# Four weight units in one transfer, and eight map units between out0 and ab

**Profile.** The page is one execution under the profiler, slowest core; times in us unless marked ns, Lnnn a source line. Parts: engine busy times, 40 slices in busy tenths (PEclk is TensorE's granted clock), DMA queues, the critical chain, the costliest instruction groups (busy, mean ns, idle before and its releaser), DMA issues.

```text
span 1221.2 us, 11951 instructions; the slowest of 8 cores (1216.0 to 1221.2 us)
## 1 busy us (share of the span) xinstructions
PE 1053.7 (86%) x5050; PEld 402.6 (33%) x5050; DVE 479.7 (39%) x764; ACT 102.0 (8%) x237; POOL 37.8 (3%) x68
## 2 busy tenths in 40 slices
PE   0377899898988999999999889989999999777766
PEld 0354564747521223333332211221212223232222
DVE  5767654645520222363221110140385686611002
ACT  0000010000000110101020100020101001014001
POOL 0000000000000000000000100020101011000001
PEclk9998899899998999999999999878889999999999
DMA  9999999999999999999999999999999999999995
GB/s 292 338 339 341 343 346 338 344 340 346 348 342 345 344 342 345 343 341 344 344 344 346 339 347 341 344 320 304 343 320 342 346 341 344 344 339 347 346 342 194
DMA packets 30135, 410.27 MB, mean 336 GB/s; under 512 B 3354, under 2 KB 3866, under 8 KB 5122
## 3 DMA queue, kind: packets, MB, share of 16 engines
q1 hardware_dynamic: 30082, 409.50, 98.1%
HBM read 408.21 MB, written 1.28 MB: 335 GB/s over the span
## 4 chain that ended last, share of the span: by engine, by line
DMA 52%; PE 44%; DVE 3%; issue 1%; ACT 0%; SPq 0%; DVEq 0%; ACTq 0%
DMA raw<-weights 52%; PE bank L450 31%; PE bank L547 5%; PE bank L506 2%; PE bank L550 2%; PE bank L638 1%; PE bank L470 1%; DVE acc L891 1%; DVE acc_odd L891 1%; PE bank L519 1%; PE bank L577 0%; PE bank L599 0%; PE bank L600 0%; DVE z L1043 0%; PE bank L587 0%
## 5 line engine op out<-in xcount | busy, mean ns | idle before, releaser
L450 PE MATMUL bank<-raw,h 128*64 128x512 f32 (+2 forms) x2560 | 486.7, 629 | 14.3 <-DMA raw<-weights 11.8
L450 PEld LDWEIGHTS bank<-raw,h 128*64 128x64 f32 (+2 forms) x2560 | 104.0, 122 | 340.1 <-issue 311.7
L891 DVE SCALAR_TENSOR_TENSOR acc<-raw,cond,acc 128x512 f32<-128x512 f32 x168 | 125.7, 748 | 213.3 <-DMA raw<-weights 213.2
L547 PE MATMUL bank<-h,raw 128*128 128x256 f32 x512 | 126.3, 409 | 28.1 <-DMA raw<-weights 28.1
L550 PE MATMUL bank<-raw,h 128*128 128x512 f32 x256 | 118.2, 615 | 16.4 <-DMA raw<-weights 16.4
L891 DVE SCALAR_TENSOR_TENSOR acc_odd<-raw,cond,acc_odd 128x512 f32<-128x512 f32 x168 | 125.4, 746 | 0.0
L547 PEld LDWEIGHTS bank<-h,raw 128*128 128x128 f32 x512 | 103.9, 206 | 50.1 <-DMA raw<-weights 34.3
L450 PE MATMUL bank<-raw,o 128*18 128x512 f32 (+1 forms) x512 | 101.2, 649 | 11.3 <-DMA raw<-weights 10.7
L1070 DVE TENSOR_TENSOR products<-u,cw 128x1612 f32<-128x1612 f32 x32 | 59.7, 1866 | 81.7 <-POOL u L1179 81.7
L506 PE MATMUL bank<-raw,uc 128*64 128x512 f32 x256 | 63.8, 641 | 24.7 <-DMA raw<-weights 24.6
L506 PE MATMUL bank<-raw,h 128*64 128x512 f32 x256 | 60.8, 614 | 17.7 <-DMA raw<-weights 17.7
(11 more groups left out here) (113 smaller groups left out, 418.1 us busy)
## 6 DMA issues: line engine op xcount, KB each, us to landing
raw<-weights SPq DMA_DIRECT2D x190, 2048.0 KB, 29.6
raw<-weights SPq DMA_DIRECT2D x3, 1024.0 KB, 10.9
cached<-cached SPq DMA_DIRECT2D x4, 640.0 KB, 29.7
x<-xT SPq DMA_DIRECT2D x2, 1024.0 KB, 30.6
raw<-weights SPq DMA_DIRECT2D x2, 512.0 KB, 31.3
cw<-conf_w SPq DMA_DIRECT2D x1, 496.0 KB, 32.7
new_k<-k_own SPq DMA_DIRECT2D x1, 416.0 KB, 32.3
new_v<-v_own SPq DMA_DIRECT2D x2, 208.0 KB
```

What stands on the lines that cost most here:

```text
L450: mm = pe.matmul(bank[a][side * i:side * i + hi - lo, 0:CHUNK], tokens[:, lo:hi], w[:, c, :], start=k == 0, stop=k == last)
L547: mm = pe.matmul(out[:, b * TL:(b + 1) * TL], w[:, t, at:at + P], h[:, kk, :], start=kk == 0 and b == 0, stop=kk == KD - 1 and b == 1)
L891: dve.scalar_tensor_tensor(to[:], w[:, t, :], cond[:, kk:kk + 1], to[:], ALU.mult, ALU.add)\
```

**Timings so far.**

| | us |
|---|---|
| time before, median of 3 runs (1225.45 to 1226.32) | 1225.85 |
| the profiled execution's own time | 1223.02 |
| its span on the slowest core (all cores: 1216.0 to 1221.2) | 1221.2 |
| PE busy (TensorE matmul) | 1053.7 (86%) |
| DVE busy (VectorE) | 479.7 (39%) |
| ACT busy (ScalarE) | 102.0 (8%) |
| first DMA queue, share of 16 engines | 98.1% |

**Computes.**

```python
def adaln(cond, w_ada, b_ada):
    m = jax.nn.silu(cond) @ w_ada + b_ada            # (2048) @ (2048, 6144)
    shift, scale, gate = jnp.split(m, 3, axis=-1)
    return shift, scale, gate

for l in range(DEPTH):                               # DEPTH = 2
    h = y * (1.0 + scale) + shift
    # l = 0: q,k,v,ga,bg,cg,xin,gb = split(h @ w_in_even, 8); attention, short conv, gates; out = [o_a, o_b] @ w_out_even
    # l = 1: a,b,g = split(h @ w_in_odd, 3); u = dwconv31(a * sigmoid(b)) + conv_b;
    #        out = (silu(layernorm(u)) * silu(g)) @ w_out_odd
    y = layernorm(ALPHA * y + gate * out, ln_g[l], ln_b[l])
```

**Patch.** Four units are one transfer, of 128 rows of 32 KB, into three places; the memory of the places is the same. The first transfer comes as one unit and then three; the last as three units, then one, whose second half follows by itself. The eight map units that stood among ab's units now stand in a row between out0 and ab, and TensorE computes them: the conditioning column is spread over 32 columns (`cond_wide`), four column groups of the array take one block each, ScalarE copies the bank, and four matmuls against a column of ones sum the partitions. VectorE no longer computes them beside the convolution.

```diff
-PAIR = 2
+PAIR = 4
 PITCH = PAIR * SLOT + P
-RAW = 6
+RAW = 3
...
-for _s in range(AB):
-    for _k in range(KD):
-        UNITS.append(("ab", _s, _k))
-        if (_s, _k) in MAP_IN_AB:
-            UNITS.append(MAP_IN_AB[_s, _k])
+UNITS += [("gap", FIRST_IN_GAP + i, u) for i in range(IN_GAP) for u in range(Q4)]
+UNITS += [("ab", _s, _k) for _s in range(AB) for _k in range(KD)]
...
+        cond_wide = placed(list(at), "cond_wide", [KD, T32])
...
-                    pieces = ((0, SLOT, first_unit), (SLOT, 2 * SLOT, whole))
+                    pieces = ((0, SLOT, first_unit), (SLOT, end, whole))
                 elif m == N_PAIRS - 1:
-                    pieces = ((0, SLOT, whole), (SLOT, SLOT + SLOT // 2, last_unit), (SLOT + SLOT // 2, 2 * SLOT, last_half))
+                    pieces = ((0, end - SLOT, whole), (end - SLOT, end - SLOT // 2, last_unit), (end - SLOT // 2, end, last_half))
...
+            def gap_unit(i, q):
+
+                w = unit(("gap", FIRST_IN_GAP + i, q), Q4)
+                for t in range(Q4):
+                    mm = pe.matmul(bank[i][T32 * t:T32 * (t + 1), 0:CHUNK], cond_wide[:, Q4 * q + t, :], w[:, t, :],
+                                   start=q == 0, stop=q == Q4 - 1)
+                mm.then_inc(unit_used, 1)
+
+            def sum_gap(i):
+
+                pe.wait_ge(gap_out, i + 1)
+                c = FIRST_IN_GAP + i
+                pe.wait_ge(mod_ready, c)
+                for b in range(Q4):
+                    mm = pe.matmul(bank[B_ADA][:, Q4 * c + b:Q4 * c + b + 1], stage[i][:, b * P:(b + 1) * P],
+                                   ones[:, 0:1], start=True, stop=True)
+                mm.then_inc(summed, 1)
+
             for b in range(Q4):
                 turn_wide("out0", 0, b)
+            pe.wait_ge(cond_wide_ready, 1)
             for g in range(QUADS):
+                gap_unit(0, g)
                 sums(0, "z", g, (z_ready, g + 1), B_S, QUADS)
             for g in range(QUADS):
+                gap_unit(1, g)
                 sums(0, "sq", g, (squared, g + 1), B_T, QUADS)
...
-                    if (s, k) == (2, 7):
-                        sum_map(FIRST_IN_AB)
+                    if s == 0 and k in (3, 7):
+                        sum_gap(k // Q4)
...
             squares(0)
+            for i in range(IN_GAP):
+                gap_bank(i)
             root(0)
...
-            for q in range(2):
-                map_unit(FIRST_IN_AB, q)
...
-                    i = c // Q4 + 2
-                    if i < Q4 * IN_AB:
-                        map_unit(FIRST_IN_AB + i // Q4, i % Q4)
-                    if i == 7:
-                        map_columns(FIRST_IN_AB)
-            map_columns(FIRST_IN_AB + 1)
-
```

More of the change, by code:

```diff
@@ L77 @@
 FIRST_CHUNKS = 2 * QUADS
-BESIDE_KV, BESIDE_WIDE, IN_AB = 10, 4, 2
+BESIDE_KV, BESIDE_WIDE, IN_GAP = 10, 4, 2
 FIRST_IN_SECTIONS = FIRST_CHUNKS + BESIDE_KV
-FIRST_IN_AB = FIRST_IN_SECTIONS + BESIDE_WIDE
+FIRST_IN_GAP = FIRST_IN_SECTIONS + BESIDE_WIDE
 O_ORDER = list(range(KD, KE)) + list(range(KD))
@@ L107 @@
 MAP_AT = {2 * Q4 * i + 2: ("ada", FIRST_IN_SECTIONS + i // Q4, i % Q4) for i in range(Q4 * BESIDE_WIDE)}
-MAP_IN_AB = {(i // 2, (6, 13)[i % 2]): ("ada", FIRST_IN_AB + i // Q4, i % Q4) for i in range(Q4 * IN_AB)}
 for _n in range(KD * len(SECTIONS)):
@@ L292, in program @@
         map_step, summed, mod_ready, x_kept = (sem(n) for n in ("map_step", "summed", "mod_ready", "x_kept"))
+        cond_wide_ready, gap_out = sem("cond_wide_ready"), sem("gap_out")
         h_ready = sem("h_ready")
@@ L379, in load @@
                 whole = unit_landed[m % RAW]
+                end = PAIR * SLOT
                 if m == 0:
-                    pieces = ((0, SLOT, first_unit), (SLOT, 2 * SLOT, whole))
+                    pieces = ((0, SLOT, first_unit), (SLOT, end, whole))
                 elif m == N_PAIRS - 1:
-                    pieces = ((0, SLOT, whole), (SLOT, SLOT + SLOT // 2, last_unit), (SLOT + SLOT // 2, 2 * SLOT, last_half))
+                    pieces = ((0, end - SLOT, whole), (end - SLOT, end - SLOT // 2, last_unit), (end - SLOT // 2, end, last_half))
                 else:
-                    pieces = ((0, 2 * SLOT, whole),)
+                    pieces = ((0, end, whole),)
                 for lo, hi, done in pieces:
@@ L444, in wide_unit @@
                             out_of_bank(pe, *before, a)
+                            if (name, s) == ("ab", 0) and a < IN_GAP:
+                                pe.wait_ge(gap_out, a + 1)
                         elif a == 0:
@@ L625, in _ @@
                 if k == KE - 2:
-                    sum_map(FIRST_IN_AB - 1)
+                    sum_map(FIRST_IN_GAP - 1)
                 wide_unit("out0", 0, k, o[:, O_ORDER[k], :], N0)
@@ L671, in _ @@
                         turn_pending()
-                    if n == 5:
-                        sum_map(FIRST_IN_AB + 1)
                     for at, quad in ((5, 5), (13, 6), (19, 7)):
@@ L785, in squares, with gap_bank @@
                        .then_inc(squared, 1)
+            def gap_bank(i):
+                used(act, ("gap", FIRST_IN_GAP + i, Q4 - 1))
+                act.activation(stage[i][:], bank[i][:, 0:CHUNK], ACT.Copy).then_inc(gap_out, 1)
             act.wait_ge(consts_ready, 1)
@@ L996, in _ @@
                         map_columns(c - 1)
-            map_columns(FIRST_IN_AB - 1)
+            dve.tensor_copy(cond_wide[:], over_tokens(cond[:], T32)).then_inc(cond_wide_ready, 1)
+            map_columns(FIRST_IN_GAP - 1)
             def residual(call, source, g):
@@ L1043, in scale @@
                 dve.tensor_tensor(z[:, q, :], z[:, q, :], over_blocks(rstd[:, 0:n], Q4), ALU.mult).then_inc(scaled, 1)
-            dve.wait_ge(mod_ready, FIRST_IN_AB)
+            dve.wait_ge(mod_ready, FIRST_IN_GAP)
             scale1, shift1 = mod[:, 4 * KD:5 * KD], mod[:, 3 * KD:4 * KD]
@@ L1063, in _, with gap_columns @@
             step(dve.memset(uc[:, :, OWN:NARROW], 0.0))
+            def gap_columns(i):
+                dve.wait_ge(summed, FIRST_IN_GAP + i + 1)
+                j = QUADS - IN_GAP + i
+                col = 5 * KD + Q4 * j
+                dve.scalar_tensor_tensor(mod[:, col:col + Q4], bank[B_ADA][:, Q4 * (FIRST_IN_GAP + i):Q4 * (FIRST_IN_GAP + i + 1)],
+                                         1.0 / T32, par_of("b_ada", col, Q4), ALU.mult, ALU.add).then_inc(mod_ready, 1)
+            for i in range(IN_GAP):
+                gap_columns(i)
             dve.wait_ge(conf_w_landed, 16)
@@ L1226 @@
             continue
-        if kind == "ada":
+        if kind in ("ada", "gap"):
             layer, section, j = CHUNKS[i]
```

**Predicted.** The weight stream, 343 GB/s in wide sections, sets the pace over most of the span. Minus 5.5 us at the pause plus 3 at the tail, about 3 less: 1223 us, between 1215 and 1231.

**Outcome.** New time over old: 1.0054, so slower.

| | us |
|---|---|
| time before, median of 16 runs | 1225.65 |
| time after, median of 16 runs (lowest 1224.77) | 1233.18 |
| ratio after to before, 95% interval | 1.0054 (1.0035 to 1.0072) |
| the profiled execution after | 1228.14 |
| its span on the slowest core (all cores: 1220.0 to 1226.3) | 1226.3 |

The change made the kernel slower, by 0.35 to 0.72%. The two medians are of all runs; the ratio leaves out three runs after and one before in which a whole die was disturbed.

A forecast was written before the change was run, and what follows sets the result against it.

The forecast's parts named there:

- The pause: Between out0 and ab: eight map units fill TensorE's pause, giving back 5 to 6 of about 7 us.
- The tail: At the last four units: three land in one piece, one unit later than the pair before; 3 us lost.
- The ring: At the head: VectorE falls up to 9 us behind, three places leave about 24 us (30 before); nothing charged.
- The way to the other side: In ab at clock 0.81: 28 us behind, stream stopped some 4 us, longer tail; about 1230 us; slower given 0.23.
- Rows of 32 KB: In the weight transfers: rows of 32 KB were credited with no gain.

**Why the prediction was wrong.**

It forecast 1223 us, faster at even odds; the kernel became 0.54% slower, about 6.6 us. The main cause: with four units (each 128 rows of 8 KB) in one transfer, all four become usable only at one moment, and at the end of the kernel TensorE pays for it. When units 376 to 379 land it has the last eight narrow units before it, 20.8 us of work on core 0, where before the change it had four when 380 and 381 landed, 9.2 us. From the last bytes of the weights to the end of the last unit the cores took 3.6 us on average before and 10.1 after. A kernel that kept transfers of two units and had only its last eight units wait in lumps (376 to 379 together, then 380 to 382) took 1.0056 of the time before (1.0043 to 1.0069); without these waits it took 0.9993. The changed kernel with each transfer issued as two halves, each with its own semaphore, took 0.9999 (0.9972 to 1.0026), and with every user waiting for both halves, on another chip, 1.0040 (1.0027 to 1.0053) of the kernel before.

The forecast was a sum of three terms: 5.5 us back in the pause between out0 and ab, 3 us lost at the tail, nothing for the coarser ring (three places of four units in memory where there were six of two). It makes 2.5 us less, which was rounded to 3. The first two terms were mis-sized, and together they turn the sign; the third was not nothing on some cores.

- **The pause: eight map units put into it give 5 to 6 us back.** This is the largest miss. The mechanism was right: the slowest core's stream went from 306 to 343 GB/s in 800 to 850 us. Its worth was read from one core. Before the change only cores 4 and 5 had the dip, at clock 0.77; the other six moved 333 to 345 GB/s and ended at 1216.0 to 1218.1 us, so mending the two could take at most 3.1 us off the 1221.2 of the slowest. With only the map units moved and computed on TensorE the kernel took 0.9993 (0.9973 to 1.0014), about 0.9 us back. With only the coarse ring all eight cores fell to 268 to 309 GB/s there and the kernel took 1.0169. The moved units pay for a hole that the coarse ring digs.
- **The tail: three units land together, one unit later than the pair that started the last chain, 3 us lost.** This step failed too. It took TensorE to be level with the stream when the last three land, and its clock to be full. The four units ahead of them have just landed in a lump as well, and a narrow unit with its sums takes up to 2.8 us, near the 3.06 us in which the stream brings one, so TensorE is still at them when the rest lands. At full clock that is 3.8 us, not far from the 3 forecast. What was priced at nothing is the clock: TensorE waits longer for a lump (4.5 us on core 0), its granted clock is 0.50 in 1192 to 1194 us, and the first two units take 5.35 us instead of 3.65. Before the change it fell at times as well, but on no core between the landing of units 380 and 381 and the end of the last unit. That makes 5.5 us on core 0, and on average over the cores, two of them at clock 0.81, the time behind the last bytes grew by 6.5 us.
- **The ring: three places of four units let the stream run on for 24 us before it stops, so nothing was charged.** Wrong where the granted clock had been 0.81 for some 50 us. In 250 to 350 us, while the units of K and V are worked off, the stream fell to 337 and 324 GB/s on core 0, 3.6 us, while a core of the kernel before at the same clock kept 343 and 345, and the kernel with the fine ring and only the map units moved kept 341 and 344. So the coarse ring holds the stream; whether by landing or by freeing in fours isn't shown, because no core of the kernel with halves met that clock there. Nor is it measured closely what this costs in the time of the whole kernel: with its last eight units landing in pairs the changed kernel took 1.0031 (1.0005 to 1.0057), so something is left when the tail is mended, but the interval is too wide to size it.
- **The way to the other side: ab falls 28 us behind at clock 0.81, about 1230 us.** This didn't happen in the trace after: in 850 to 950 us, inside ab, every core had a granted clock of 1.00 and moved 343 GB/s and more. That this figure came near the 1233 measured is luck.
- **Rows of 32 KB: nothing credited.** That held: with rows of 16 KB and the rest the same the kernel took 0.9999 or 1.0040, by how its units were waited for.

From one trace of each kernel, averaged over the cores: the last bytes landed 1.1 us earlier after the change, in spite of the held stretches, and the time behind them was 6.5 us longer. That makes 5.4 us, where the ratio of the runs' times, which are those of the slowest core, says 6.6.

The Trainium skill, "DMA: Bandwidth & Descriptors", section "Why a DMA increments its semaphore by 16 and not by 1", says that only the full count means that all data landed. This kernel waits for that count, and its trace agrees: units 376 to 378 are used only when 379 is there, at 1190.1 us. The same page's section "Rules for kernel authors" asks for 128 partitions and at least 1 MiB in a DMA. The kernel before had 2 MB; doubling that, with half the places, cost 1.69% when nothing else was changed.

**What to carry to other kernels.**

The size of a transfer is also the size of the wait: the consumer starts a whole transfer late, and at the end of the stream it has that transfer and the one before it still to do. When units are merged into larger transfers, read the last two landings and count the consumer's work behind them, and give each part its own semaphore. Ask too at which clock TensorE comes out of the longer wait: a fallen clock shows no cost in these traces while TensorE had the stream to wait for, and 1.7 us where eight units stood before it. A dip read on the slowest core is worth only what the other cores can follow: look at all of them before crediting its removal.

**What the runs showed that was not expected.**

- The order of the weights in memory may matter a little. On the second chip, on cores whose clock was high in the K and V section, the kernel with halves and a wait for both, its rows laid out for four units together (pitch 33,280 bytes) had units 376 to 379 landed at 1187.2 to 1190.3 us (six cores), and the one with only the last eight units in lumps, its rows laid out for two (pitch 16,896 bytes), at 1192.3 to 1195.8 (the same six), though both issue transfers of 16 KB rows. In 300 to 1180 us their slowest cores moved 301.7 and 300.7 MB on the first queue. That is some 4.7 us of stream at that unit and 3.8 at the last bytes, from one trace of each; the pitch, the places and the issue order all differ between the two, and which of them does it wasn't tried.
- With the coarse ring the time seems to follow the clock. The 13 runs after that stand behind the ratio lie between 1224.77 and 1242.22 us; the highest has cores 2 and 3 at mean clocks of 0.907 and 0.905, with spans of 1239.2 and 1240.4 us, and cores 6 and 7 at 0.950 with 1220.9 and 1222.6. With two units in a transfer and six places (and the map units moved) a run had cores 6 and 7 at 0.906 and 0.909 and their spans were 1221.9 and 1221.6 us. Why the clock falls to 0.81 on some cores in one execution and not in the next stays open.
